# A depthwise convolution split into four 32-channel column strips over time-shifted copies, with history matmuls, the first FFN slabs and the first output tile moved

**Profiler page.** One profiled execution on the slowest core, in us unless ns is written; L12 is line 12 of the kernel. 1 busy time (PEld: TensorE's weight loads), 2 busy tenths in 40 slices (PEclk: granted clock), 3 DMA queues, 4 the chain that ended last, 5 costly groups with the idle time before them and its releaser, 6 DMA issues.

```text
span 2082.8 us, 32747 instructions; the slowest of 8 cores (2063.3 to 2082.8 us)
## 1 busy us (share of the span) xinstructions
PE 1807.6 (87%) x13533; PEld 1228.9 (59%) x13582; DVE 503.0 (24%) x893; ACT 503.1 (24%) x917; POOL 144.7 (7%) x108
## 2 busy tenths in 40 slices
PE   2796588878786499978978999999999998899998
PEld 1354465655554245534445666666666667799987
DVE  3115433553543222212430111111111110000004
ACT  4215544454544223332111000000100000000101
POOL 0000001111010210000000000000000000000000
PEclk9997789999998699989979999999999999899998
DMA  9566075655561269105526866776667789567444
GB/s 232 123 81 122 28 100 73 99 88 102 84 105 37 65 74 155 17 2 147 159 53 63 82 73 76 81 78 63 73 81 72 81 97 187 87 74 95 57 77 165
DMA packets 253471, 187.94 MB, mean 90 GB/s; under 512 B 3067, under 2 KB 246139, under 8 KB 249007
## 3 DMA queue, kind: packets, MB, share of 16 engines
q0 software_dynamic: 202048, 111.15, 46.8%
q1 hardware_dynamic: 51277, 74.68, 12.2%
HBM read 270.96 MB, written 27.91 MB: 143 GB/s over the span
## 4 chain that ended last, share of the span: by engine, by line
PE 81%; ACT 5%; DVE 4%; issue 4%; DMA 4%; another core or an unknown queue 1%; POOL 0%; DVEq 0%; ACTq 0%; SPq 0%; POOLq 0%
PE PS L450 43%; PE PS L722 15%; PE PS L525 5%; PE PS L643 5%; PE PS L302 3%; PE PS L337 3%; DMA arena<-xall 2%; PE PS L472 1%; ACT arena L746 1%; DMA arena<-sc 1%; DVE arena L1175 1%; PE PS L704 1%; DMA arena<-w_up 1%; PE PS L633 1%
## 5 line engine op out<-in xcount | busy, mean ns | idle before, releaser
L450 PE MATMUL PS<-arena 128*128 128x344 bf16 (+3 forms) x6144 | 938.3, 315 | 15.1 <-DMA arena<-w_up 10.3
L450 PEld LDWEIGHTS PS<-arena 128*128 128x128 bf16 x6144 | 603.4, 99 | 328.7 <-issue 16.7
L722 PE MATMUL PS<-arena 128*128 128x256 bf16 x2816 | 314.8, 276 | 14.2 <-DMA arena<-w_down 13.4
L722 PEld LDWEIGHTS PS<-arena 128*128 128x128 bf16 x2816 | 277.9, 99 | 49.4 <-issue 14.6
L1387 DVE TENSOR_TENSOR arena<-PS,arena 128x352 bf16<-128x352 f32 (+1 forms) x132 | 68.5, 519 | 563.3 <-PE PS L450 563.3
L976 ACT ACTIVATE arena<-PS 128x352 f32<-128x352 f32 (+1 forms) x132 | 60.6, 459 | 554.6 <-PE PS L450 554.6
L525 PE MATMUL PS<-arena 128*128 128x512 bf16 x482 | 111.4, 390 | 11.3 <-DVE arena L1253 5.4
L285 PE MATMUL PS<-arena 128*128 128x128 bf16 (+2 forms) x288 | 31.2, 296 | 94.4 <-ACT arena L755 65.2
L643 PE MATMUL PS<-arena 128*128 128x512 bf16 x437 | 99.0, 385 | 1.4 <-ACT arena L968 0.9
L994 ACT ACTIVATE arena<-arena 128x256 bf16<-128x256 f32 x64 | 26.7, 417 | 298.4 <-DVE arena L1419 298.4
L1419 DVE TENSOR_TENSOR arena<-PS,arena 128x256 f32<-128x256 f32 x64 | 27.2, 424 | 289.6 <-PE PS L722 280.7
(11 more groups left out here) (190 smaller groups left out, 1179.4 us busy)
## 6 DMA issues: line engine op xcount, KB each, us to landing
arena<-xall SPq DMA_DIRECT2D x24, 1024.0 KB, 9.1
arena<-w_in POOLq DMA_DIRECT2D x24, 1024.0 KB, 14.3
arena<-w_gate POOLq DMA_DIRECT2D x22, 1024.0 KB, 17.4
arena<-w_up POOLq DMA_DIRECT2D x22, 1024.0 KB, 21.7
arena<-w_down POOLq DMA_DIRECT2D x8, 2816.0 KB, 26.9
arena<-w_in POOLq DMA_DIRECT2D x4, 2048.0 KB, 37.5
arena<-sh SPq DMA_DIRECT2D x16, 512.0 KB, 4.3
shn<-arena SPq DMA_DIRECT2D x16, 512.0 KB, 3.2
```

The lines of the kernel that those rows point to most:

```text
L450: ins = e.matmul(ps(b)[:, 0:n], w[:, k, m * 128:(m + 1) * 128], src3[:, k, c0:c0 + n], start=(k == 0), stop=(k == 15))
L722: ins = e.matmul(ps(j % 7)[:, 0:256], hm3[:, k, ti * 128:ti * 128 + 128], w[:, k, :], start=(k == 0), stop=(k == NFF - 1))
```

**Old kernel.**

- median of 3 runs: 2082.89 us
- profiled execution: 2084.29 us
- its span on the slowest core (core 0): 2082.8 us
- spans of the 8 cores: 2063.3 to 2082.8 us
- granted TensorE clock, core 0: 0.941
- TensorE matmuls busy: 1807.6 us (87%)
- VectorE, ScalarE busy: 503.0, 503.1 us
- convolution matmuls, L525: 111.4 us
- FFN and projection matmuls, L450: 938.3 us
- weight load of a convolution matmul, L525: 97 ns median
- TensorE busy in 703 to 733 us: 2.24 of 30 us, clock 0.58
- 733 to 890 us: 156.27 of 157 us, clock 0.99
- 890 to 944 us: 33.94 of 54 us, clock 0.84
- 944 to 1095 us (output projection): 135.36 of 151 us, clock 0.90

**Reference program.**

```
z = rmsnorm(h) @ w_in                      # q, f, i, og | ga, gb
# group A: chunked gated linear recurrence (8 heads of 128) -> o_a
# group B, 1024 channels:
u    = ga * sigmoid(gb)
ucat = concat([conv_buf, u], axis=time)    # 30 rows of history
c    = depthwise_conv(ucat, conv_w)        # width 31, one filter per channel
       + conv_b
new_buf = ucat[:, -30:]
mu, var = mean and variance of c over each 128-channel group, per token
o_b  = silu((c - mu) * rsqrt(var + EPS) * gn_g + gn_b)
# merge
h = h + concat([o_a, o_b]) @ w_out
h = h + (silu(rmsnorm(h) @ w_gate) * (rmsnorm(h) @ w_up)) @ w_down
```

**Modification.** Each group of 128 channels is cut into four sets q of 32. DMA makes, for each set, four copies of its u on four blocks of 32 partitions, shifted by d = 0 to 3 time steps (`shift`). One matmul with a stationary operand of 128x32 then takes four taps of 32 channels, and eight of them (j) all taps; the fourth tap of the last is zero. The four sets write to four strips of 32 partitions of one PSUM bank, in turn of q. The mean is no longer in the matrices: `back_cb` writes the result to bf16, a matmul by -1/128 adds it to the same bank, and `back_sq` squares it. The history matmuls (`hist`) go behind group 2. After group 4 the last three convolutions are woven with the first 13 of 16 contraction steps of the four blocks of the first output tile (`out_part`). The loads of the first FFN slabs (w_gate and w_up) both wait for the last convolution alone; before, that of w_up waited for the last output matmul. The loads of the residual tiles wait for the normalised group 6. Arena addresses move to make room.

```diff
 # TensorE
             def back_conv(g):
-                D3, u = Dg_[g % 2], ub_[g % 3]
+                D4, U4 = D4_[g % 2], U4_[g % 2]
                 e.wait_ge(v_cv.s, v_cv.at("D", g))
-                e.wait_ge(v_cu.s, v_cu.at(3 * g + 2))
+                e.wait_ge(d_U[g % 2].s, d_U[g % 2].at(g))
...
                 for hf in range(2):
-                    for j in range(31):
-                        ins = e.matmul(ps(4 + hf), D3[:, j, :], u[:, hf * 512 + j:hf * 512 + j + 512],
-                                       start=(j == 0), stop=(j == 30))
+                    for j in range(8):
+                        for q in range(4):
+                            t0 = hf * 512 + 4 * j
+                            ins = e.matmul(ps(cbank(g) + hf)[32 * q:32 * q + 32, :], D4[:, q, j, :],
+                                           U4[:, q, t0:t0 + 512], start=(j == 0), stop=False, skip_group_check=True)
                     ins.then_inc(p_cv.on("c", g, hf), 1)
+            def back_mean(g):
+                for hf in range(2):
+                    e.wait_ge(a_cv.s, a_cv.at("cb", g, hf))
+                    e.matmul(ps(cbank(g) + hf), negb, csq[:, hf * 512:hf * 512 + 512], start=False, stop=True,
+                             skip_group_check=True).then_inc(p_cv.on("m", g, hf), 1)
...
-            e.wait_ge(g_pr.s, g_pr.at(3))
-            for g in range(8):        # history matmuls, ahead of the loop
...
-            for g in range(8):
-                back_conv(g)
-                if g + 3 < 8:
-                    front_unit(g + 3, 0)
-                back_norm(g)
-                if g + 3 < 8:
-                    front_unit(g + 3, 1)
-                    front_unit(g + 3, 2)
+            for g in range(5):
+                back_conv(g)
+                front_unit(g + 3, 0)
+                back_mean(g)
+                front_unit(g + 3, 1)
+                back_var(g)
+                front_unit(g + 3, 2)
...
+                if g == 2:
+                    hist()
+            def out_part(j):
...
+                for k in range(13):
+                    e.matmul(ps(out_b(j)), mix3[:, k, 0:128], wo[cb][:, k, :], start=(k == 0), stop=False)
...
+            back_conv(5)
+            out_part(0)
+            back_mean(5)
+            back_conv(6)
+            back_var(5)
...
+            back_conv(7)
+            back_var(6)
+            out_part(1)
+            back_mean(7)
+            out_part(2)
+            back_var(7)
+            out_part(3)
 # VectorE
-                e.tensor_tensor(out=Dg_[g % 2], in0=idcb.unsqueeze(1).to_broadcast([128, 31, 128]),
-                                in1=cwh[:, g * 31:g * 31 + 31].unsqueeze(2).to_broadcast([128, 31, 128]),
+                e.tensor_tensor(out=D4_[g % 2].rearrange("p s j c -> p (s j) c"),
+                                in0=dmb.unsqueeze(1).to_broadcast([128, 32, 32]),
+                                in1=cw4[:, g * 32:g * 32 + 32].unsqueeze(2).to_broadcast([128, 32, 32]),
 # GpSimd's queue: first FFN slabs
                     if fp == 0:
-                        if i == 0:
-                            e.wait_ge(p_cv.s, p_cv.at("c", 7, 1))
-                        else:
-                            e.wait_ge(v_cx.s, v_cx.at("gS"))
+                        e.wait_ge(p_cv.s, p_cv.at("c", 7, 1))
                     elif fp == 1:
-                        e.wait_ge(p_out.s, p_out.at(31))
+                        e.wait_ge(v_out.s, v_out.at(31))
...
-                    if (fp, i) == (0, 1):
-                        e.wait_ge(p_out.s, p_out.at(31))
 # SyncE's queue
+            def shift(g):
+                e.wait_ge(v_cu.s, v_cu.at(3 * g + 2))
+                if g >= 2:
+                    e.wait_ge(p_cv.s, p_cv.at("c", g - 2, 1))
+                elif g == 1:
+                    e.wait_ge(p_rec.s, p_rec.at("dS", 3, 3, 1))
+                U4, u = U4_[g % 2], ub_[g % 2]
+                for q in range(4):
+                    for d in range(4):
+                        ins = e.dma_start(out=U4[d * 32:d * 32 + 32, q, :], in_=u[q * 32:q * 32 + 32, d:d + 1052])
...
+            shift(0)
+            S0_store(13)
+            S0_store(14)
+            scin_load(1)
+            S0_store(15)
+            scin_load(2)
+            So_store(3)
+            shift(1)
+            scin_load(3)
+            shift(2)
...
+            e.wait_ge(a_cv.s, a_cv.at("mix", 6))
             xc_load(0)
```

More of the change, by code:

```diff
@@ L182, in build_nc @@
         cSq = T(24984, 64).bitcast(BF)
[L183 to L188, removed]
+        scin = T(48232, 1024)
+        wrp = T(49256, 1024)
+        prodb = [T(39904 + i * 512, 512).bitcast(BF) for i in range(4)]
+        wo = [w3(a, 4096, 512) for a in (18712, 10520, 41832, 45928)]
+        xin2 = [T(37736, 2048), T(39784, 2048)]
         ht_ = [T(14616, 2048), T(16664, 2048)]
@@ L260, in build_nc, with cbank, out_b @@
         OUT_ORDER = [(0, 0), (0, 3), (0, 2), (0, 1)] + [(ti, cb) for ti in range(1, 8) for cb in range(4)]
+        def cbank(g):
+            return 1 if g == 6 else 4
+        def out_b(j):
+            return (0, 3, 1, 2)[j] if j < 4 else j % 6
         def ffn_order(fp):
@@ L530, in back_norm, with back_var @@
+            def back_var(g):
+                if g:
+                    e.wait_ge(a_cv.s, a_cv.at("rs", g - 1))
                 for hf in range(2):
                     e.wait_ge(a_cv.s, a_cv.at("sq", g, hf))
-                    if g:
-                        e.wait_ge(a_cv.s, a_cv.at("rs", g - 1))
-                    else:
[L535 to L539, removed]
+                    ins = e.matmul(ps(6 + hf), onesb, csq[:, hf * 512:hf * 512 + 512], start=True, stop=True)
+                ins.then_inc(p_cv.on("n", g), 1)
@@ L559, in pe, with oS_norm, hist @@
                         n3 += 1
[L561 to L565, removed]
-            e.wait_ge(g_pr.s, g_pr.at(3))
-            for g in range(8):
[L568 to L571, removed]
-            for g in range(8):
-                back_conv(g)
-                if g + 3 < 8:
-                    front_unit(g + 3, 0)
-                back_norm(g)
-                if g + 3 < 8:
-                    front_unit(g + 3, 1)
-                    front_unit(g + 3, 2)
+            def oS_norm():
+                e.wait_ge(a_cx.s, a_cx.at("oSq"))
+                misc_free()
+                e.matmul(ps(3)[:, 0:128], onesb, oSq, start=True, stop=True).then_inc(p_cx.on("on"), 1)
+            def hist():
+                e.wait_ge(g_pr.s, g_pr.at(3))
+                misc_free()
+                for g in range(8):
+                    for tt in range(4):
+                        ins = e.matmul(ps(3)[:, g * 16:g * 16 + 16], prodb[tt][0:120, g * 128:(g + 1) * 128],
+                                       ind3[0:120, tt, :], start=(tt == 0), stop=(tt == 3))
+                ins.then_inc(p_cx.on("hist"), 1)
+            for g in range(5):
+                back_conv(g)
+                front_unit(g + 3, 0)
[3 more added lines that the diff above has]
+                front_unit(g + 3, 2)
+                if g == 0:
+                    oS_norm()
                 if g == 1:
@@ L582, in pe @@
                     tails(0)
[L583 to L588, removed]
-            e.wait_ge(a_cx.s, a_cx.at("cSq"))
-            e.wait_ge(v_cv.s, v_cv.at("cr", 7))
-            e.matmul(ps(4)[:, 0:128], onesb, cSq, start=True, stop=True).then_inc(p_cx.on("cn"), 1)
+                if g == 2:
+                    hist()
+            def out_part(j):
+                cb = OUT_ORDER[j][1]
+                e.wait_ge(d_wo[cb].s, d_wo[cb].at())
+                if j == 0:
+                    e.wait_ge(v_cu.s, v_cu.at(23))
+                elif j == 1:
+                    e.wait_ge(v_cx.s, v_cx.at("rS"))
+                else:
+                    e.wait_ge(v_cv.s, v_cv.at("cr", 6))
+                e.wait_ge(a_cv.s, a_cv.at("mix", 4))
+                for k in range(13):
+                    e.matmul(ps(out_b(j)), mix3[:, k, 0:128], wo[cb][:, k, :], start=(k == 0), stop=False)
+            misc_free()
+            tails(1)
+            for h in range(8):
+                e.wait_ge(v_rec.s, v_rec.at("mix", h // 2, 3, h % 2))
+            back_conv(5)
[3 more added lines that the diff above has]
+            back_var(5)
+            e.wait_ge(v_cx.s, v_cx.at("cS2"))
+            misc_free()
+            e.matmul(ps(3)[:, 0:128], idc_f, cS, start=True, stop=True).then_inc(p_cx.on("cm"), 1)
+            back_mean(6)
+            e.wait_ge(a_cx.s, a_cx.at("cSq"))
+            e.matmul(ps(3)[:, 128:256], onesb, cSq, start=True, stop=True).then_inc(p_cx.on("cn"), 1)
+            back_conv(7)
[5 more added lines that the diff above has]
+            out_part(3)
             def h_tile(ti):
@@ L625, in pe @@
+                return out_b(j)
             for j, (ti, cb) in enumerate(OUT_ORDER):
                 if ti == 0:
-                    e.wait_ge(d_wo[cb].s, d_wo[cb].at())
-                    for c in range(8):
```

(134 more changed lines are left out.)

147 lines of the change are left out of this document (64 added, 83 removed).

**Forecast.** The prediction took TensorE as the bound where the change acts. From 2083 us it took 111 up to the first output tile and 10 for the FFN's w_up wait, and gave back 4: 1966 us, range 1942 to 2025.

**Outcome.** Change in run time: -5.3%.

The kernel became faster: 0.947 of the kernel before, 95% interval 0.943 to 0.950, about 1972 us against 2083. The forecast was 1966 us, 1942 to 2025.

What follows compares the result with a forecast made beforehand.

Steps and rivals of the forecast that it cites:

- The strips overlap: Convolution: 64 strip matmuls a group cost 13.8 us in turn, 3.45 overlapped perfectly; taken as 4.3, about 77 us go.
- the history wait "leaves the path": TensorE's critical path: the 22.32 us wait for GpSimd's history products and the 5.44 us behind it go.
- The tail: Last three convolutions (13 us), 64 output matmuls (15), some 12 of unhidden ScalarE and VectorE chain: tile 0 done near 848.
- The FFN's first slab: FFN: its 10.31 us wait for w_up goes, as that slab no longer waits for the last output matmul.
- later residual tiles and for the clock: Give-back of 4 us for residual tiles that load later and for the clock in the tail.
- Strips in turn: Convolutions: if strips run one after the other, only waits go, about 45 us, giving 2038 us.

**Why the prediction was right, and where it was off.**

The main cause of the faster kernel is that four matmuls of 32 columns run at the same time. With everything else of the change kept and only matmuls of the full 128 columns put back, 62 a group as before (on the small matrices, so that their output is no convolution), the kernel took 2032 us instead of about 1972, and the stretch from the end of the recurrence's projections to the end of the first output tile took 221.9 us instead of 160.9. The kernel before needed 258.4 us for it. These are times of core 1. So the strips gave 61 us, and the rest of the change, taken together, 36. Where the load of w_in is issued early enough too, so that no wait for it is left, the stretch takes 143.7 us, and the strips are worth 78 of it.

1. **The strips overlap.** The prediction took 4.3 us for a group of 64 strip matmuls, without a row to show it. It was 3.57 us, against 13.8 (an estimate, 64 times 0.215 us) for 64 in turn: a factor of 3.9. That term was too large by 6 us over eight groups. In the trace a set of four matmuls starts within 10 to 25 ns and the next set 215 ns behind it. The Trainium skill, "TensorEngine Tiling (Array Packing)", section "Key Properties", says that different tiles can run weight loads and matmuls in parallel; the trace agrees. The Trainium skill, "TensorE: Matmul & The Clock Gate", section "Measured speedup vs the span model", gives a measured speedup of 2.38 times for three column tiles; these four reached 3.9.

2. **The step that failed: the history wait "leaves the path".** The prediction counted the 22 us wait for GpSimd's products and the 5 us behind it as gained for good. The wait left its place, but the w_in load of groups 4 and 5 stands behind the same products in GpSimd's queue, and the prediction had no term for it. TensorE came to the projection that needs this load 51 us earlier: 28 by the wait that had moved and what hung on it, 21 mostly by two shorter convolutions, 3 by an earlier start. It waited 15.5 us there on core 1, and 8.6 to 17.0 on the eight cores. With the history matmuls put back in front the kernel took the same time, 0.945 against 0.947 of the kernel before. With the load issued ahead of the products it took 1957 us, and the stretch shrank from 160.9 to 143.7 us. The prediction had reckoned 144 us for that stretch (848 - 703.9): its sum was right for a kernel without this wait, and 17 us too short for this one. That the total was still within 6 us of the forecast is in good part luck. Outside the stretch the prediction counted 6 us gained. On the slowest core before (core 0) and core 1 after, the recurrence ended 7.5 us earlier, the way from the first output tile to the FFN was 8.9 us shorter and the rest 2.7, together 19.

3. **The tail.** Forecast: 40 us from convolution 5 to the end of the first output tile (808 to 848). Measured: 41.4. With its 52 output matmuls behind the normalisation instead of between the convolutions it took 46.1, with new waits of 3.04 and 2.75 us for ScalarE. So TensorE has idle time there, set by the chain of ScalarE and VectorE, which these matmuls fill. Of the 4.7 us, 1.9 are lost again, as the next 96 output matmuls take 22.76 us instead of 20.88, at a granted clock of 0.92 instead of 1.00. Ahead of the last convolution TensorE still waits 4.47 us for VectorE, and the convolution then takes 5.2 us instead of 3.6, at a granted clock of 0.69 in that stretch against 1.00 for an undelayed one.

4. **The FFN's first slab.** The forecast 10.3 us were core 0's; on core 1 the wait for w_up was 7.15 us. It is gone, and the stretch from the first output tile to the FFN is 5.7 us shorter. So 1.4 us are lost again on core 1, where the prediction gave back 4 for later residual tiles and for the clock. The 96 output matmuls behind the first tile are enough to account for them: 22.76 us after against 20.88 before, at 0.92 against 1.00 of the clock.

5. **Strips in turn.** The prediction put a kernel whose strips run one after the other, and which gains only the waits, at 2038 us. The full-width matmuls in the new order took 2032. Strips written one after the other were no such kernel: at 7.99 us a group they still overlapped in part, and it took 1999 us.

6. **Not foreseen: gain ahead of the stretch.** The recurrence's last projection ends 2.8 us earlier on core 1. Over the eight cores it ended between 690.8 and 703.6 us before, median 696.5, and in the six variants of the changed kernel between 684.9 and 701.7, median 688.6. So some 8 us are gained there in the middle, but single cores scatter by more than that. Part of it is the stall of two VectorE operations told in the last section. Why the new kernel mostly escapes it was not tested, and neither was the stretch behind the FFN's start, 3.2 us longer on core 1.

**What to carry to other kernels.**

When a step gets four times shorter, look at what its old length was hiding: list the loads that the next steps need, where each stands in its queue, and how much time it had to land (here 50 us, turned into 7 for a load that takes some 22). Look too at what new transfers stand in front of in their queue: here 16 shift copies stood ahead of the load that the last product waited for. Two waits that hang on the same producer are paid once, so moving one of them gains little until the other moves too; here one reordered issue of a load gave a further 17 us. Narrow matmuls that write different 32-partition strips should stand next to each other in the queue: the same 64 took 3.57 us interleaved and 7.99 us strip by strip.

**What the runs showed of the hardware.**

- Strip matmuls written one strip after the other, eight of each, still overlap in part. Of 64 the first four and the last four start singly, 215 ns apart, and the 56 between in pairs, 6 to 17 ns apart; a group takes 7.99 us. The count fits the last four of each strip running beside the first four of the next, though the rows don't name the strips. So such an order is no way to measure strips that don't overlap.
- Two VectorE operations took 2.4 us longer beside GpSimd's work, on core 1, in the recurrence, well ahead of the convolutions. VectorE before:

```profile
474.27 3.28 DVE L1134 SCALAR_TENSOR_TENSOR arena<-arena 128x256 bf16<-128x256 f32 x2 [0.17 <-ACT arena L852]
```

and GpSimd before:

```profile
474.19 1.14 POOL L1462 DMA_DIRECT2D arena<-w_in  x1 [19.07 <-DMA arena<-sh]
475.35 1.91 POOL L1446 TENSOR_TENSOR arena<-arena 128x1024 f32<-128x1024 f32 x1
```

After, VectorE:

```profile
474.55 0.88 DVE L1193 SCALAR_TENSOR_TENSOR arena<-arena 128x256 bf16<-128x256 f32 x2 [0.17 <-DVE arena L1188]
```

and GpSimd:

```profile
474.83 1.14 POOL L1532 DMA_DIRECT2D arena<-w_in  x1 [19.07 <-DMA arena<-sh]
475.98 1.91 POOL L1516 TENSOR_TENSOR arena<-arena 128x1024 f32<-128x1024 f32 x1
```

Before, the pair of VectorE ran from 474.27 to 477.55 us and ended 0.3 us behind GpSimd's arithmetic (477.26); after, it was done at 475.43, ahead of that operation's start. TensorE before:

```profile
478.73 1.01 PE L381 MATMUL PS<-arena 128*128 128x128 bf16 x8 [5.09 <-DVE arena L1161]
479.96 5.04 PE L450 MATMUL PS<-arena 128*128 128x384 bf16 x16
```

and after:

```profile
476.61 0.61 PE L390 MATMUL PS<-arena 128*128 128x128 bf16 x8 [2.33 <-DVE arena L1220]
477.28 2.76 PE L459 MATMUL PS<-arena 128*128 128x384 bf16 x16
```

The longer wait, 5.09 against 2.33 us, is followed by slower matmuls: the granted clock was 0.62 in 476 to 485 us before, and 1.00 in 476 to 481 us after. Before, the pair took 3.28 us on all eight cores. In the changed kernel and its six variants it took 0.88 us in 49 of 56 cases and 3.63 in seven, with GpSimd's rows starting at the same distances behind it, 0.28 and 1.43 us, in all 56. So the starts in the rows don't tell when the stall comes. The Trainium skill, "SBUF — State Buffer", section "SBUF: two separate sides", says that a VectorE operation with two inputs in SBUF and a GpSimd operation that reads SBUF want the same pair of ports under an exclusive lock, and that the one that starts first has it for the whole instruction while the other is blocked. That VectorE's pair ends 0.3 us behind GpSimd's operation agrees with that. The order does not show it: by the rows VectorE's second operation starts first (474.67 against 475.35 us). No run here tested it.
